# The causal masks of the mLSTM layer: added by VectorE, one unit ahead, instead of by GpSimd

## The diff under test

The mask's addition leaves GpSimd's list and enters VectorE's. It has the same operands and is done in place. VectorE adds the masks of units 0 and 1 before its first L1550, and from then on that of unit n + 1 ahead of the L1550 of unit n. ScalarE's exponential still waits for `k_a`, which the mask's addition raises; GpSimd no longer waits for its own additions.

```diff
@@ ml_gpsimd
                 ins.then_inc(k_ar, 1)
-                g.wait_ge(k_ar, n + 1)
-                mask = cst[:, CST_COLS["neg_fwd"][0]:CST_COLS["neg_fwd"][0] + 2 * P]
-                g.tensor_tensor(e[:, :, tb:tb + 2, :].rearrange("p j b t -> p j (b t)"),
-                                e[:, :, tb:tb + 2, :].rearrange("p j b t -> p j (b t)"),
-                                mask.rearrange("p (j t) -> p j t", j=1).to_broadcast([P, 2, 2 * P]), ALU.add
-                                ).then_inc(k_a, 1)
@@ ml_dve
+            def mask(n):
+                tb = n % TB
+                v.wait_ge(k_ar, n + 1)
+                neg = cst[:, CST_COLS["neg_fwd"][0]:CST_COLS["neg_fwd"][0] + 2 * P]
+                e = ME[n % 3][:, :, tb:tb + 2, :].rearrange("p j b t -> p j (b t)")
+                v.tensor_tensor(e, e, neg.rearrange("p (j t) -> p j t", j=1).to_broadcast([P, 2, 2 * P]), ALU.add
+                                ).then_inc(k_a, 1)
+
+            mask(0)
             for n in range(MN + 2):
+                if n + 1 < MN:
+                    mask(n + 1)
                 if n < MN:
                     tb = n % TB
                     v.wait_ge(k_e, n + 1)
```

## What the kernel has to compute

```python
def mlstm_chunkwise(q, k, v, log_i, log_f):
    lower = jnp.tril(jnp.ones((CHUNK, CHUNK), bool))
    def step(carry, inp):
        ...
        b = jnp.cumsum(fj, axis=-1)
        a = b + m[..., None]
        D = jnp.where(lower, b[..., :, None] - b[..., None, :] + ij[..., None, :], -jnp.inf)
        m_t = jnp.maximum(a, jnp.max(D, axis=-1))
        s = jnp.einsum('bhtd,bhsd->bhts', qj, kj) * jnp.exp(D - m_t[..., None])
        ...
h_fwd = mlstm_chunkwise(q, k, v, g[0, 0], jax.nn.log_sigmoid(g[0, 1]))
h_bwd = flip(mlstm_chunkwise(flip(q), flip(k), flip(v), flip(g[1, 0]), flip(jax.nn.log_sigmoid(g[1, 1]))))
hs = rms_norm_2((h_fwd + h_bwd).transpose(0, 2, 1, 3)) * head_gain
```

## The kernel as it stood

| | |
|---|---|
| runs | 2200.04 us median of 3 (2189.47 to 2201.12) |
| profiled execution | 2201.4 us, its span 2199.6 us |
| TensorE clock over the span | 0.956 of full speed |
| busy over the span | PE 92%, DVE 45%, ACT 33%, POOL 35% |
| stage of the change | first POOL addition at 1649.29 us, last unit's L1550 at 1718.99 us, next dense matmul at 1728.22 us |

### Profiler output for the unedited kernel

One profiled execution on the slowest core, in us unless ns is written; L12 is line 12 of the kernel. 1 busy time (PEld: TensorE's weight loads), 2 busy tenths in 40 slices (PEclk: granted clock), 3 DMA queues, 4 the chain that ended last, 5 costly groups with the idle time before them and its releaser, 6 DMA issues. The chain is left out here.

```text
span 2199.6 us, 24672 instructions
## 1 busy us (share of the span) xinstructions
PE 2030.1 (92%) x9328; PEld 1614.8 (73%) x9328; DVE 984.9 (45%) x1218; ACT 728.4 (33%) x838; POOL 779.7 (35%) x225
## 2 busy tenths in 40 slices
PE   5999978988899999988798999999988898999999
PEld 4855856867677888766476888887788776888887
DVE  3133142133785176276626643651868424431430
ACT  3243123332443233333523332223325533332221
POOL 2300301434333444431032444434249343444433
PEclk8999957999899999989998999999999999999999
DMA  4200201224343444230033534543122122223223
GB/s 159 84 1 19 87 20 38 76 89 154 137 161 117 173 165 161 89 108 36 1 144 117 194 121 160 191 142 113 70 94 80 39 96 74 98 73 109 95 78 103
DMA packets 45923, 223.76 MB, mean 102 GB/s; under 512 B 4880, under 2 KB 9104, under 8 KB 31008
## 3 DMA queue, kind: packets, MB, share of 16 engines
q1 hardware_dynamic: 45424, 221.00, 28.9%
q10 hardware_dynamic: 432, 1.84, 0.2%
HBM read 220.68 MB, written 2.13 MB: 101 GB/s over the span
## 5 line engine op out<-in xcount | busy, mean ns | idle before, releaser
L1667 POOL TENSOR_TENSOR wl<-raw,wh 128x2048 fp32r<-128x2048 f32 (+2 forms) x173 | 718.7, 4156 | 1398.8 <-ACT wh L340 1398.8
L373 PE MATMUL pairs<-xh,wh 128*128 128x512 f32 x1464 | 578.9, 395 | 25.2 <-POOL wl L1667 17.6
L373 PE MATMUL pairs<-xh,wl 128*128 128x512 f32 x1464 | 573.8, 392 | 0.0
L373 PE MATMUL pairs<-xl,wh 128*128 128x512 f32 x1464 | 573.4, 392 | 0.0
L340 ACT ACTIVATE wh<-raw 128x2048 fp32r<-128x2048 f32 x173 | 330.0, 1908 | 292.4 <-PE pairs L395 150.9
L373 PEld LDWEIGHTS pairs<-xh,wh 128*128 128x128 f32 x1464 | 277.4, 190 | 93.5 <-issue 12.0
L373 PEld LDWEIGHTS pairs<-xl,wh 128*128 128x128 f32 x1464 | 277.2, 189 | 58.6
L373 PEld LDWEIGHTS pairs<-xh,wl 128*128 128x128 f32 x1464 | 277.2, 189 | 58.5 <-issue 1.5
L558 DVE TENSOR_TENSOR zl<-arena,zh 128x512 f32 (+1 forms) x66 | 209.7, 3177 | 92.9 <-ACT zh L529 92.9
L395 PE MATMUL pairs<-zh,wh 128*128 128x512 f32 x518 | 204.4, 395 | 12.9 <-POOL wl L1667 12.8
L395 PE MATMUL pairs<-zl,wh 128*128 128x512 f32 x518 | 202.7, 391 | 0.0
(11 more groups left out here) (254 smaller groups left out, 2426.3 us busy)
## 6 DMA issues: line engine op xcount, KB each, us to landing
raw<-in_w SPq DMA_DIRECT2D x115, 1024.0 KB, 4.9
arena<-in_ada SPq DMA_DIRECT2D x96, 512.0 KB, 4.2
raw<-in_w SPq DMA_DIRECT2D x48, 704.0 KB, 4.0
raw<-in_w SPq DMA_DIRECT2D x10, 512.0 KB, 3.4
arena<-mx_rows SPq DMA_DIRECT2D x16, 256.0 KB, 3.7
h<-in_xT SPq DMA_DIRECT2D x4, 512.0 KB, 9.1
outT<-h SPq DMA_DIRECT2D x8, 256.0 KB, 4.4
arena<-in_pool ACTq DMA_DIRECT2D x1, 1024.0 KB, 8.1
```

Source lines behind the costliest of these rows:

```text
L373: mm = p.matmul(pairs[:, 2 * slot + m, :], w[:, slot, at:at + P], src[part][:, k, :], start=(k == 0 and w is wh and part == 0), stop=(k == ...
L1667: g.tensor_tensor(wl[:, slot, 0:w], raw[:, slot, 0:w], wh[:, slot, 0:w].bitcast(F), ALU.subtract).then_inc(lo_done, 1)
```

## Measured

About level: a run takes 0.35% more time than it did.

Device time 2207.9 us (median of 20 runs) against 2199.35 us before (20 runs); the ratio is 1.0035, 95% interval 1.0019 to 1.0051. One of the 20 runs with the change took 2524.47 us at a mean granted clock of 0.76 and is not in the ratio. The profiled execution spans 2206.6 us against 2199.6. The kernel is slower by 8.6 us between the medians and by 7.7 us (0.35%) by the ratio: less than the 0.5% that the prediction took as its bound, and still a difference, since the interval lies wholly above 1.

What follows compares the result with a forecast made beforehand. VectorE was taken to bound the changed loop at 4.33 us a unit. Entry +5.4 and units 3 to 14 +3.1 summed to +8.5 us, forecast 2208 us, range of 8 in 10 2197 to 2217.

Steps and rivals of the forecast that it cites:

- The bound: Loop, units 3 to 14: VectorE sets the pace, busy 49.97 of 51.98 us, 4.33 us a unit.
- VectorE held by GpSimd's additions: Loop: VectorE instructions with two SBUF inputs stand still while GpSimd adds; 0.91 us a unit beyond 3.42 free of stops.
- the prediction's second count: Loop: held time from the L1567 group, 24 pieces of 808 ns where a free one shows 290; 1.0 us a unit.
- GpSimd's 1.3 us off the path: Loop: the 1.3 us a unit taken from GpSimd becomes idle time, giving only less time in which VectorE is held.
- Price of a mask: Loop: each mask costs 0.60 us of VectorE's list, with nothing to hide it.
- T of 4.59: Time a unit with the change, from T = 3.42 + 0.60 + 2.59/T; bounds 4.2 and 4.93 us.
- The mask itself not held: Running loop: the mask falls into GpSimd's idle time, about a microsecond to spare; rival, held in every unit, 2223, chance 0.10.
- The entry: Loop's start: first L1550 +3.2 us, unit 2 +5.2, +5.4 when the steady part begins; lower bound +4.0.
- The end: After unit 15's L1550: the 9.2 us to the first dense matmul stay, and the stage's shift reaches the end whole.
- The clock: TensorE at the loop's entry: slow stretch already in the shifted rows, nothing added; up to +1.6 us for a second one.
- The rival of a clock that falls inside the loop: TensorE's lower clock makes scores and values 7.2 us and sets the unit: +40 us, 2240; chance 0.05.
- The sum: Whole kernel: 5.4 at the entry + 3.1 over 12 units = +8.5 us, 2208; bounds +2.4 and +14.

Runs made afterwards that it cites:

- mask_twice: The changed kernel with each mask added a second time on VectorE, behind a semaphore of its own; median 2217.7 us.
- one_input: The kernel before with the two L1567 summing max(t, 0) instead of t x t, so one SBUF input instead of two; median 2188.6 us.
- squares_scalar: The kernel before with the squares and their sums (L1567) moved to ScalarE, masks still on GpSimd; median 2183.26 us, ratio 0.9966.
- no_mask: The kernel before without any mask, the exponential waiting for GpSimd's additions (output not causal); median 2181.33 us.
- mask_behind: The changed kernel with the mask of unit n + 1 right behind the L1550 of unit n instead of ahead of it; median 2211.71 us.
- rest_on_vector: The changed kernel with the masks of units 0 to 3 left on GpSimd, VectorE adding those of units 4 to 15; median 2204.92 us.
- up_late: The kernel before with ScalarE's rounding of weights in dense stages up0 and up1 moved behind its Gelu; median 2217.86 us.
- one_input_mask_vector: The changed kernel with the two L1567 summing max(t, 0), one SBUF input instead of two; median 2191.26 us.

## Review

### Why the prediction came out right, point by point

- **The bound.** VectorE as the pace of the loop: shown by mask_twice (+0.42 us a unit up to unit 12, with VectorE waiting for nobody) and by one_input and squares_scalar, which only take from VectorE and get 0.45 us a unit.
- **VectorE held by GpSimd's additions**: one_input shows it. The size, 0.91 us a unit, was too low: `head_out` falls in 2 of the 12 units (7 and 11) and takes 1.32 us of the list, 0.22 us a unit and not 0.35. So a unit free of stops is 3.29 us and the held time 1.04, which is what the prediction's second count gave (1.0). Its removal gains only 0.45, since GpSimd's 3.80 and TensorE's 3.75 us come next.
- **GpSimd's 1.3 us off the path**: no_mask shows 0.19 us a unit, 2.9 us over the loop, against the forecast T of 4.05 by the same formula (4.14 measured).
- **Price of a mask**, 0.60 us of VectorE's list: 0.58 measured (1688.30 to 1688.88).
- **T of 4.59**: 4.53. The sum over 12 units was forecast as +3.1, measured +2.4. The difference is a miscount: 12 masks at 0.60 were charged, 7.2 us, where 11 at 0.58 stand, 6.4. The held time came back as the formula said: 0.91 to 0.56 forecast, 1.04 to 0.71 measured. With two masks the formula gave back too little (0.06 us a unit more than with one, where some 0.3 came): fair for one step, not a law.
- **The mask itself not held** in the running loop: 660 ns on average. mask_behind shows the other case.
- **The entry**: first L1550 +2.65 us for +3.2, unit 2 +5.15 for +5.2, unit 3 +5.26 for +5.4. The two masks took 2.72 us where 3.2 were worked out. What the prediction called a term of the entry is in part the step into the order one ahead (rest_on_vector); the change has both at the same place, so its sum held.
- **The end**: from unit 15 to the first dense matmul 10.4 us instead of 9.2, since the slow stretch now falls on the last values product; the first nine dense matmuls gain 1.6 us by it, and up to the tenth it is 12.6 against 13.0. "The 9.2 us stay" was wrong by its letter and right within 0.4 us up to there. Behind it 1.4 us are lost that no term of the sum stands for; "the stage's shift reaches the end whole" was wrong.
- **The clock**: one slow stretch at the entry as before, in which scores and values took 0.5 us longer; 1.00 between units 3 and 15. The rival of a clock that falls inside the loop was not far: it did so in rest_on_vector, mask_behind and mask_twice. It cost 1.1 us in the first of them, not the 2.9 us in every unit that the rival had.
- **The sum**: +8.5 forecast; 8.7 from the last copy to the end of the span in both pairs of traces, 8.6 between the medians. The mechanism is right, but that the number agrees so well is partly luck: 0.1 too much at the entry, 0.7 too much in the loop and 0.4 us at the end are made up for by the 1.4 us behind the stage.

### What to carry to other kernels

Work taken from an engine that waits for buffers turns into waiting, and the same work given to the engine that others wait for is paid in full, even if that engine does it twice as fast. Before moving an elementwise instruction between GpSimd and VectorE, count the VectorE instructions with two SBUF inputs that fall beside GpSimd's: taking those away (squares_scalar) gained more than any place of the mask. "One unit ahead" in an in-order list cost a step of about 2 us at both units where it was begun, since what it waits for comes through a ring of three buffers. And an ahead-of-time instruction belongs where its partner engine is idle: a place 1.5 us later cost over 0.3 us a unit. When a T is compared between kernels, look at the granted clock of that loop first, and count the instructions between the two marks.

### What the hardware showed beyond that

**Two courses of one program.** The 20 runs of the kernel before fall into three at 2186.68 to 2189.47 us and 17 at 2198.40 to 2202.49; all kernels without up_late's edit but rest_on_vector show such a gap. The traces place it in the stages up0 and up1, and in which of GpSimd and VectorE starts first there. The last copy ahead of the loop starts at 1636.95 and 1635.06 us in the traces of no_mask and squares_scalar, whose executions lie at the lower level (2181.38 and 2176.83), and at 1651.63 to 1654.21 in the nine others without up_late's edit. In the profiled execution of before, GpSimd's subtraction starts 0.13 us ahead of the second convolution step, which stands still with all that follows:

```profile
623.28 4.60 POOL L1667 TENSOR_TENSOR wl<-raw,wh 128x2048 fp32r<-128x2048 f32 x1 [8.04 <-ACT wh L340]
...
647.12 4.59 POOL L1667 TENSOR_TENSOR wl<-raw,wh 128x2048 fp32r<-128x2048 f32 x1 [8.05 <-ACT wh L340]
```

```profile
623.41 5.02 DVE L549 SCALAR_TENSOR_TENSOR arena<-arena,par 128x512 f32<-128x512 f32 x1 [0.15 <-DVE arena L546]
```

In that of no_mask, whose code for this stage is the same, the convolution is in front, and GpSimd's subtraction, begun 0.08 us behind the third step (630.43), takes 5.16 us instead of 4.60:

```profile
630.51 5.16 POOL L1661 TENSOR_TENSOR wl<-raw,wh 128x2048 fp32r<-128x2048 f32 x1 [5.73 <-ACT wh L340]
641.39 5.15 POOL L1661 TENSOR_TENSOR wl<-raw,wh 128x2048 fp32r<-128x2048 f32 x1 [5.72 <-ACT wh L340]
```

```profile
629.52 0.75 DVE L549 SCALAR_TENSOR_TENSOR arena<-arena,par 128x512 f32<-128x512 f32 x1 [0.16 <-DVE arena L546]
```

There each chunk takes 10.88 us (630.51 to 641.39), in before two take 23.84 (623.28 to 647.12). In both traces the stage stays in its course from chunk to chunk. It decides 10 to 20 us of the whole time, more than the change does, and it puts the medians of one_input_mask_vector (2191.26) and no_mask (2181.33) where they say nothing of their edits. What tips an execution into one course was not found; an edit that forces the good one is left open, up_late forces a third and worse one.
